# Four row buffers instead of eight for the gathered v rows in three of four rounds, panels kept in the others, keys loaded once per layer, and products of zeros

## The edit

Outside the last round v rows use buffers 0 to 3 of the eight; the diagonals keep their eight. Panels `w2` and `w3` of `route00` are loaded into the v buffers and `i0` into u buffers 4 to 7, outside the ring; `w3` then serves `route01` as well. After that, v buffers 4 to 7 hold the second output panel (`u1`) of `fox0`, which serves `fox1` as well. The keys are loaded for a layer's first tile alone, and the queries of the second fox tile move to the gain buffer so that the keys survive. TensorE gets products of zeros (512 columns, into an unused bank) ahead of some steps of the middle stage and of `route00`.

```diff
+BETWEEN = {"c0": 1, "S4a": 1, "P3a": 1, "S5a": 1, "P4a": 1, "P5a": 1, "S6a": 1, "S7a": 1, "P6a": 3, "P7a": 1, "o0": 2, "u0": 1}
...
-USES = [key for key in ORDER if key[1][0] in "wqkvuH" or key[1] == "i0"]
-LAST_USE = {("route00", "i0"): ("route00", "i1")}
+IN_ROWS = [("route00", name) for name in ("i0", "w2", "w3")] + [("fox0", "u1")]
+KEPT = {("route01", "w3"): ("route00", "w3"), ("fox1", "u1"): ("fox0", "u1")}
+USES = [key for key in ORDER if key[1][0] in "wqkvuH" and key not in IN_ROWS and key not in KEPT]
...
-LAST_ROUND, WIDE = (len(WINDOWS) - 1) * SLOTS, 2 * RING
+LAST_ROUND, WIDE, FEW = (len(WINDOWS) - 1) * SLOTS, 2 * RING, RING // 2
 def v_place(n):
-    return n % RING if n < LAST_ROUND else (n - LAST_ROUND) % WIDE
+    return n % FEW if n < LAST_ROUND else (n - LAST_ROUND) % WIDE
...
 def v_before(n):
+    m = n - LAST_ROUND
+    return n - FEW if m < FEW else n - WIDE if m >= WIDE else None
+def diag_place(n):
+    return n % RING if n < LAST_ROUND else (n - LAST_ROUND) % WIDE
+def diag_before(n):
     m = n - LAST_ROUND
     return n - RING if m < RING else n - WIDE if m >= WIDE else None
...
+        in_rows = [Z[:, at * D:at * D + PANEL] for at in (RING // 2, RING, RING + FEW, RING + FEW)]
...
-        qT = z(PAIRS, P)
+        qT = [z(PAIRS, P), gain[:, 0, 0:D].rearrange("p (a b) -> p a b", a=PAIRS)]
...
+            def load_in_rows(n):
+                sp.dma_start(in_rows[n], panels[panel_source(IN_ROWS[n])]).then_inc(in_rows_landed[n], 16)
             for i, key in enumerate(USES):
...
                 sp.dma_start(ring[:, n % 2, :], panels[panel_source(key)]).then_inc(landed[n % 2][0], 16)
+                if key == ("middle", "H3"):
+                    load_in_rows(1)
+                    load_in_rows(2)
+                elif key == ("middle", "u1"):
+                    filled(sp, ("middle", "C1"))
+                    load_in_rows(0)
+                elif key == ("fox0", "q0"):
+                    filled(sp, ("route01", "w3"))
+                    load_in_rows(3)
...
-            def idle(n):
+            def idle(n, to=7):
                 for _ in range(n):
-                    mm(ps[:, 7, :], zero[:, :], const("upto"), start=True, stop=True)
+                    mm(ps[:, to, :], zero[:, :], const("upto"), start=True, stop=True)
             def second_tile():
                 if NORMED[turns]:
-                    idle(2)
+                    idle(4 if TURNED[turns] == "xn" else 2)
...
             def late_panel(key):
+                key = KEPT.get(key, key)
+                if key in IN_ROWS:
+                    pe.wait_ge(in_rows_landed[IN_ROWS.index(key)], 16)
+                    return in_rows[IN_ROWS.index(key)]
...
-                        last = mm(ps[:, c, :], diag[s], vrow[s][:, c * NC:(c + 1) * NC],
+                        last = mm(ps[:, c, :], diag[diag_place(n)], vrow[s][:, c * NC:(c + 1) * NC],
...
+                            if key == ("route00", "y0"):
+                                idle(3, 0)
...
-                            pe.wait_ge(keys_landed, 16 * (TILES * layer + t + 1))
+                            pe.wait_ge(keys_landed, 16 * (layer + 1))
...
+                        idle(BETWEEN.get(name, 0), 0)                 # middle(), ahead of each step
...
-                        if name == "y0":
+                        if name == "y0" and t == 0:                   # ScalarE: load of the keys
...
-                    if n >= RING:
+                    if n == RING // 2:
+                        filled(pool, ("route00", "i1"))               # gather_u
+                    elif n >= RING:
                         pool.wait_ge(u_used, n - RING + 1)
...
-                    if v_before(n) is None:
+                    if n == 0:
+                        filled(pool, IN_ROWS[1])                      # gather_v
+                    elif v_before(n) is None:
                         filled(pool, ("route11", "w3"))
-                    elif n >= RING:
+                    elif n >= FEW:
                         pool.wait_ge(v_used, v_before(n) + 1)
```

More of the change, by code:

```diff
@@ L184, in piece_of @@
     return pieces_before(window) + sum(first * TOPK <= slot for first, _ in CHOSEN[window])
-LAST_ROUND, WIDE = (len(WINDOWS) - 1) * SLOTS, 2 * RING
+LAST_ROUND, WIDE, FEW = (len(WINDOWS) - 1) * SLOTS, 2 * RING, RING // 2
 def v_place(n):
-    return n % RING if n < LAST_ROUND else (n - LAST_ROUND) % WIDE
+    return n % FEW if n < LAST_ROUND else (n - LAST_ROUND) % WIDE
 def v_landings(n):
     if n < LAST_ROUND:
-        return n // RING + 1
-    return (n - LAST_ROUND) // WIDE + 1 + (LAST_ROUND // RING if v_place(n) < RING else 0)
+        return n // FEW + 1
+    return (n - LAST_ROUND) // WIDE + 1 + (LAST_ROUND // FEW if v_place(n) < FEW else 0)
 def v_before(n):
+    m = n - LAST_ROUND
[3 more added lines that the diff above has]
+def diag_before(n):
     m = n - LAST_ROUND
@@ L489, in build @@
         panel_used = sem("panel_used")
+        in_rows_landed = [sem(f"panel_in_rows{n}_landed") for n in range(len(IN_ROWS))]
         gain_landed = [sem(f"gain_landed{k}") for k in range(2)]
@@ L660, in _ @@
                 else:
-                    filled(sp, LAST_USE.get(USES[i - 2], USES[i - 2]))
+                    filled(sp, USES[i - 2])
                 sp.dma_start(ring[:, n % 2, :], panels[panel_source(key)]).then_inc(landed[n % 2][0], 16)
+                if key == ("middle", "H3"):
[7 more added lines that the diff above has]
+                    load_in_rows(3)
             for t in range(TILES):
@@ L1161, in fox_scores @@
                     at, one = to[:, j * keys:(j + 1) * keys], m * HD + 2 * pair + m
-                    mm(at, qT[own, pair, :], kT[own, pair, 0:keys], start=True, stop=False)
+                    mm(at, qT[t][own, pair, :], kT[own, pair, 0:keys], start=True, stop=False)
                     last = mm(at, over(ident[own, one:one + 1], [[0, P]]), cT[own, 0:keys], start=False, stop=True)
@@ L1184, in fox @@
                             i = int(name[1])
-                            turn_projected(key, (qT if kind == "Q" else kT)[:, 4 * i:4 * i + 4, t * P * (kind == "K"):][:, :, 0:P])
+                            turn_projected(key, (qT[t] if kind == "Q" else kT)[:, 4 * i:4 * i + 4, t * P * (kind == "K"):][:, :, 0:P])
                         elif kind == "c":
@@ L1446, in expert_gates @@
                         continue
-                    if v_before(n) is None:
+                    if diag_before(n) is None:
                         filled(act, ("route11", "w3"))
                     elif n >= RING:
-                        act.wait_ge(v_used, v_before(n) + 1)
-                    f(diag[v_place(n)], ident, ACT.Copy, scale=own[:, s:s + 1]).then_inc(diag_ready, 1)
+                        act.wait_ge(v_used, diag_before(n) + 1)
+                    f(diag[diag_place(n)], ident, ACT.Copy, scale=own[:, s:s + 1]).then_inc(diag_ready, 1)
             def load_late_gain(name):
@@ L1590, in fox @@
                         elif kind in "qQ":
-                            copy_bank(key, qT[:, 4 * i:4 * i + 4, :], fours(key))
+                            copy_bank(key, qT[t][:, 4 * i:4 * i + 4, :], fours(key))
                         elif kind in "kK":
@@ L2366, in gather_v @@
                     s, slot = v_place(n), n % SLOTS
-                    if v_before(n) is None:
+                    if n == 0:
+                        filled(pool, IN_ROWS[1])
+                    elif v_before(n) is None:
                         filled(pool, ("route11", "w3"))
-                    elif n >= RING:
+                    elif n >= FEW:
                         pool.wait_ge(v_used, v_before(n) + 1)
```

## What the kernel has to compute

```python
def peer_ffn(x, w_q, sub_keys, u, v):
    q = (x @ w_q).reshape(B, S, PEER_HEADS, 2, hq)
    s_half = jnp.einsum('bshpc,hpkc->bshpk', q, sub_keys)
    top_s, top_i = lax.top_k(s_half, PEER_TOPK)                # 16 of 128 keys, twice
    cand_s = top_s[..., 0, :, None] + top_s[..., 1, None, :]
    cand_i = top_i[..., 0, :, None] * PEER_N_KEYS + top_i[..., 1, None, :]
    best_s, best_pos = lax.top_k(cand_s.reshape(B, S, PEER_HEADS, n_cand), PEER_TOPK)
    experts = jnp.take_along_axis(cand_i.reshape(B, S, PEER_HEADS, n_cand), best_pos, axis=-1)
    gate = jax.nn.softmax(best_s, axis=-1)
    ...
    h = jax.nn.gelu(jnp.einsum('ted,td->te', u[ec], xc))       # ec: 128 experts of a token
    return jnp.einsum('te,ted->td', gc * h, v[ec])

def second_block(x, ...):
    h = x
    for i in range(2):                                         # nsa_mixer, then fox_mixer
        h = h + mixers[i](rms_norm(h, attn_norms[i]), *mixer_args[i])
        h = h + peer_ffn(rms_norm(h, ffn_norms[i]), *peer_args[i])
    return rms_norm(h, final_norm)
```

## The kernel as it stood

| what | value |
|---|---|
| time, median of three runs (lowest to highest) | 2401.0 us (2400.31 to 2401.82) |
| the profiled execution: own time, span | 2398.14 us, 2396.0 us |
| busy share of the span: PE, DVE, POOL, ACT | 88%, 59%, 42%, 37% |
| granted TensorE clock, mean of the span | 0.95 |
| HBM read over the span | 752.28 MB, 316 GB/s |
| chain of waits: PE, DMA, DVE, POOL | 54%, 22%, 11%, 6% |

### One profiled run, no edit

The page is one execution under the profiler, slowest core; times in us unless marked ns, Lnnn a source line. Parts: engine busy times, 40 slices in busy tenths (PEclk is TensorE's granted clock), DMA queues, the critical chain, the costliest instruction groups (busy, mean ns, idle before and its releaser), DMA issues.

```text
span 2396.0 us, 24173 instructions
## 1 busy us (share of the span) xinstructions
PE 2107.4 (88%) x7244; PEld 1235.8 (52%) x7244; DVE 1424.8 (59%) x3008; ACT 876.1 (37%) x2121; POOL 995.7 (42%) x1076
## 2 busy tenths in 40 slices
PE   7889999899999886799888999898899989777776
PEld 5768877678867642354343444343345434323332
DVE  3574455464476439875486755456755539684444
ACT  3544544644444413373232234222324323222222
POOL 0100000000000016667557547556655756777774
PEclk9999999999999798899898999998999999999999
DMA  8425545145535359899999999999999999999998
GB/s 302 171 79 185 193 158 206 57 167 180 188 140 184 115 231 411 341 391 409 411 413 409 413 414 409 413 416 408 412 414 374 399 413 404 410 409 409 409 410 320
DMA packets 172681, 754.69 MB, mean 315 GB/s; under 512 B 19184, under 2 KB 19344, under 8 KB 152736
## 3 DMA queue, kind: packets, MB, share of 16 engines
q0 software_dynamic: 148640, 544.05, 57.3%
q1 hardware_dynamic: 21584, 197.14, 22.1%
q10 hardware_dynamic: 2352, 12.24, 1.4%
HBM read 752.28 MB, written 4.22 MB: 316 GB/s over the span
## 4 chain that ended last, share of the span: by engine, by line
PE 54%; DMA 22%; DVE 11%; POOL 6%; issue 4%; ACT 2%; DVEq 1%; ACTq 0%; SPq 0%; POOLq 0%
PE ps L965 16%; DMA Z<-v,experts 14%; PE ps L704 8%; PE ps L706 7%; PE ps L705 7%; PE ps L985 7%; DMA Z<-u,experts 5%; DVE Z L1999 4%; POOL Z L2358 3%; DMA ring<-v,experts 2%; POOL Z L2371 2%; PE ps L1040 1%; DMA ring<-panels 1%; PE ps L1105 1%; DVE ring_lo L1821 1%
## 5 line engine op out<-in xcount | busy, mean ns | idle before, releaser
L965 PE MATMUL ps<-Z 128*128 128x512 f32 x1792 | 859.4, 636 | 163.8 <-DMA Z<-v,experts 137.6
L1999 DVE CUSTOM_DVE_ANT_0 Z<-Z,ps 128x1024 f32<-128x1024 f32 x512 | 609.7, 1219 | 331.3 <-DMA Z<-u,experts 318.3
L965 PEld LDWEIGHTS ps<-Z 128*128 128x128 f32 x1792 | 356.4, 204 | 627.8 <-issue 422.3
L2358 POOL DMA_INDIRECT Z<-u,experts x512 | 482.9, 943 | 339.0 <-issue 134.8
L2371 POOL DMA_INDIRECT Z<-v,experts x448 | 428.4, 956 | 272.1 <-PE ps L965 178.7
L1821 DVE TENSOR_TENSOR ring_lo<-ring,ring_hi 128x1024 fp32r<-128x1024 f32 x212 | 247.7, 1220 | 191.0 <-ACT ring_hi L1272 190.8
L985 PE MATMUL ps<-ring,o 128*128 128x512 f32 x560 | 247.6, 596 | 0.7 <-ACT o L1459 0.7
L704 PE MATMUL ps<-ring_hi,xT_lo 128*128 128x512 f32 x592 | 237.0, 400 | 12.8 <-DVE xT_lo L1869 7.6
L705 PE MATMUL ps<-ring_lo,xT 128*128 128x512 f32 x592 | 232.2, 392 | 0.0
L706 PE MATMUL ps<-ring_hi,xT 128*128 128x512 f32 x592 | 232.1, 392 | 0.0
L1434 ACT ACTIVATE hdot<-hdot 128x4 f32<-128x4 f32 x128 | 26.4, 206 | 543.8 <-DVE hdot L1999 543.7
(11 more groups left out here) (276 smaller groups left out, 2222.5 us busy)
## 6 DMA issues: line engine op xcount, KB each, us to landing
ring<-panels SPq DMA_DIRECT2D x106, 1024.0 KB, 4.9
ring<-panels SPq DMA_DIRECT2D x40, 2048.0 KB, 10.4
Z<-u,experts POOLq DMA_INDIRECT x512, 14.3
Z<-v,experts POOLq DMA_INDIRECT x448, 14.7
gain<-gains ACTq DMA_DIRECT2D x4, 1024.0 KB, 5.0
pj<-keys ACTq DMA_DIRECT2D x4, 1024.0 KB, 8.2
bias_lines<-bias_line POOLq DMA_DIRECT2D x1, 3072.0 KB, 15.6
gain<-gains ACTq DMA_DIRECT2D x5, 512.0 KB, 6.8
```

The source lines that it names most:

```text
L965: last = mm(ps[:, c, :], diag[s], vrow[s][:, c * NC:(c + 1) * NC], start=slot == 0, stop=slot == SLOTS - 1 or n == SUMMED[-1] - 1)
L1999: v.tensor_tensor_reduce(out=row, in0=row, in1=dotted, scale=1.0, scalar=0.0, op0=ALU.mult, op1=ALU.add, accum_out=hdot[:, t, slot:slot + 1])\
L2358: g.indirect_dma_start(out=urow[s], out_offset=None, in_=(u0, u1)[layer], in_offset=bass.IndirectOffsetOnAxis(ap=experts[:, t, slot:slot + ...
```

## Measured

Slower: a run takes 1.6% more time than it did.

The changed kernel takes 2438.5 us as the median of 8 runs (2430.3 to 2440.9), the kernel before 2399.5 us (2395.0 to 2401.8). The ratio is 1.0159, 95% interval 1.0144 to 1.0175: 38 us slower. The profiled execution took 2445.53 us, its span is 2443.3 us; it is slower than the eight timed ones, so the differences in the table come to 47 us.

A forecast was written before the change was run, and what follows sets the result against it. The prediction took the DMA engines, full at some 412 GB/s from about 880 us, to bound the kernel. Its terms, -20 us for bytes, -3 us for zeros and +8 us for four buffers, gave -15 us: 2386 us, range 2368 to 2408.

The forecast's parts named there:

- The bytes: In the stream of gathered rows: 8.4 MB of panels and key loads taken out, 20 us saved at 412 GB/s.
- The zeros: In the middle stage: products of zeros hold the clock up, an estimated 4 us, partly spent again; 3 us in the sum.
- Four buffers: In the rounds' ticks: v rows wait for the product four places earlier; the shallower queue costs 8 us.
- the stream should hold in quiet ticks: In ticks with four v buffers: product, issue and transfer start need about 5 us of about 9 us queued.
- bursts of other work: In the rounds: other work on VectorE or TensorE empties the shallower queue sooner, put at 8 us.
- counter-case: At GpSimd's v gathers: 0.4 us lost in each of 96 ticks, 38 us against 23 us saved, 2416 us; slower had 0.19.

## Review

### Why the prediction was wrong

It forecast 15 us less, 2386 us, and the kernel became 38 us slower. The main cause is the wait that comes with four v buffers: put alone into the kernel before, as a wait for the product four rows back in the first three rounds, it costs 44 us (ratio 1.0183, interval 1.0159 to 1.0206).

**The bytes.** The prediction took 8.4 MB out of the stream, 20 us at 412 GB/s. The trace bears out the bytes: HBM reads fall from 752.28 to 745.99 MB, which is the two panels and two key loads, and one more panel moves ahead of the stream. But they did not all pay. With the v buffers back at eight, and so without the two kept panels, the remaining parts brought 11 us (ratio 0.9956) for some 4.2 MB and the zeros together. That gain times the loss by the wait alone is 1.0138, and the whole change has 1.0159; had the other 4.2 MB brought their 10 us, it would be near 1.0096, further off than the intervals allow. As far as the parts add up, the two kept panels brought nothing. No run tried them alone; a likely reason is that a stream which runs at 372 to 390 GB/s because rows are issued too late is not limited by its bytes.

**The zeros.** The prediction put 3 us net on products of zeros that keep TensorE's clock up ahead of the rounds. The granted clock rose from 0.78 to 0.97 between 780 and 840 us and from 0.93 to 1.00 between 840 and 900 us (1.00 is 2.4 GHz, 0.50 the lower level of 1.2 GHz), but some zeros stood on the chain of waits themselves. The first dot of the rounds, with all that lies ahead of it, came 1.5 us earlier in the two executions compared. Over all profiled executions it came at 896.5 to 900.6 us in the three kernels with the zeros and at 900.0 to 905.9 us in the five without, 5 us earlier in the mean; the zeros alone were not measured.

**Four buffers: the step that failed.** The prediction said that at the time a v row may be issued "at most seven rows are still queued, about 9 us of work", that product, issue and start of a transfer need about 5 us of it, and that "the stream should hold in quiet ticks"; it put 8 us on bursts of other work. That term measured 44 us, and it stood in the wrong ticks. With the wait alone, the 96 ticks of the first three rounds (four rows of u and four of v each) became 58 us longer in the profiled execution: 53 us of that lie in the 51 ticks in which TensorE has less than 2.5 us of work beside the products, 6 us in the 32 ticks in which it has 5 us or more. The same wait in the last round alone, where TensorE has little to do but the products, cost 28 us (ratio 1.0115). Two terms were mis-sized, and one effect was left out:

- The rows in front. Seven queued rows would have needed GpSimd to issue the u rows in between on time. It issues in order, one row in 1.24 us (0.94 us and a gap of 0.30 us), so eight rows take 9.9 us of a tick's 10.2 us: what it loses behind a product it can hardly make up. In the second and third round 5.1 rows were in flight with four buffers, the row just issued included, and 11.1 before. So about four rows were ahead, not seven; by an estimate that is 5 us of transfers at 412 GB/s, no more than the 5 us that the prediction itself asked for.
- The trip. A buffer is free for the next row only after issue, transfer to the last byte, and product; the trip runs from the issue of a row to that of the row four places on. With the wait in the last round alone, and the granted clock at 1.00, it took 10.2 us, as long as the transfers of a tick, and the stream held at 408 GB/s. That leaves no room. Where the clock was 0.88 in the mean the rate was 381 GB/s, while the kernel before has 409 GB/s there with 0.91. In one tick, with the clock at 1.2 GHz, the first product took 3.8 us instead of 2.0 us, and the trips of its four rows were 10.3, 12.0, 12.4 and 12.9 us. The prediction had no term for products delayed by the clock; that they make the loss of this round is read from one trace and was not tried by itself. The Trainium skill, "DMA: Bandwidth & Descriptors", section "Anatomy of one DMA — SWDGE (gpsimd) path", gives a fixed cost of about 2.0 us and bytes over 436 GB/s; by it a row of 0.52 MB alone takes an estimated 3.2 us. The shortest gather in the changed kernel took 4.2 us from issue to landing, more than that estimate.
- Catching up. A deep queue goes on filling while other work of TensorE holds up the products, and the next ticks use up the rows that have landed: 13 of the 96 ticks of the kernel before are shorter than 9.9 us, less than their own transfers take. With the wait four rows back 4 are, with six rows back 11. The prediction looked only at whether the queue runs dry.

The loss is one of depth: with the wait six rows back it is 9 us (ratio 1.0039) instead of 44 us. The prediction's own counter-case, a shallow queue that loses 0.4 us in each of 96 ticks, had the size: 44 us over 96 ticks are 0.46 us in the mean, though many ticks lose nothing and some 2 to 5 us. It came to only 2416 us because it kept all 23 us of savings. It had the profile's row for it, the 178.7 us for which GpSimd waited for products before v gathers. Behind them the queue was eleven rows deep, and the stream ran at 408 to 412 GB/s all the same; the forecast took that to stay so.

Issuing u and v rows in turn does not cure it: with four buffers the kernel then took 2459 us, with eight 2400.5 us. Why it is 20 us worse than the changed kernel with four stays open.

### What to carry to other kernels

Before a buffer is taken from a stream of gathers, work out the trip of one place, from issue over the full landing time and the use to the next issue. With as many buffers as a step has rows, a step cannot be shorter than the trip; where the trip is already as long as the transfers of a step, whatever delays a use makes the step longer. A long time from issue to landing in the profile of a saturated stream is the depth of the queue. That depth lets the issuing engine wait for free and lets the stream catch up after a stretch in which another engine set the pace, so look at the short steps, not only at the mean. Bytes saved count only where bytes still set the pace.

### What was not expected of the hardware

The busy share of the DMA engines hides the loss. From 1300 to 2000 us it is 0.99 in the changed kernel and 1.02 before, while the rate is 388 and 408 GB/s; with the wait four rows back in the last round alone it is 1.00 at 387 GB/s from 2110 to 2350 us, after 1.03 at 409 GB/s. A share near one is no proof that the engines could not move more; the rate beside it tells.

To issue a 512 KB gather takes GpSimd 0.94 us and a gap of 0.30 us, with four buffers as with eight. In the changed kernel a gather has landed 4.2 us after its issue at the earliest; the median is 6.2 to 7.0 us where about five rows are in flight, and 14 to 17 us where eleven are.
